# A transformer step on eight cores: the last token tile's projections go between the first attention steps

## The diff under test

Four edits of the order of `plan`.

1. Of the projections loop before the attentions, tile 4 is taken out. Its values blocks go in pairs behind the scores of attention steps 1 and 2, its queries and keys behind those of step 3.
2. The last eight down products of phase 0 no longer stand in one row. Two lie ahead of each of tile 0's four values blocks.
3. In phase 2 the norm sum of tile 1 goes from the end of `out_proj(2)` to behind the first gate product of step (0, 0), and the scaling of tile 1 from step (0, 0) into step (1, 0).
4. A new entry, `table`, lets ScalarE take an Ln of one element ahead of the squares of the last tile.

```
         if sq:
-            norm(*sq)
...
+        if sq and sq != (2, 1):
+            norm(*sq)
...
-          2: {(0, 0): (2, 1), (0, 1): (2, 2, 0), ...
+          2: {(1, 0): (2, 1), (0, 1): (2, 2, 0), ...
...
+                if (ph, g, t, q) == (2, 0, 0, 0):
+                    norm(2, 1)
+                thirds = early or nm == (2, 1)
+                if nm and not todo and not (thirds and q == 3):
+                    scale(*nm, range(3 * q, min(3 * q + 3, NCH)) if thirds else range(2 * q, 2 * q + 2))
...
-        for dc in range(NCH):
+        for dc in range(NCH if ph == 2 else 0):
             down(ph, *pend[0], dc)
...
-        for b in range(4):
+        for b in range(4 if t < 4 else 0):
+            if t == 0:
+                down(0, 10, 4, 2 * b)
+                down(0, 10, 4, 2 * b + 1)
             proj("vn", 0, 4 * t + b)
...
-        proj("qn", 0, t)
-        proj("kn", 0, t)
+        if t < 4:
+            proj("qn", 0, t)
+            proj("kn", 0, t)
...
+    FILL = {1: [("vn", 0, 16), ("vn", 0, 17)], 2: [("vn", 0, 18), ("vn", 0, 19)], 3: [("qn", 0, 4), ("kn", 0, 4)]}
...
         plan.append(("S", s))
         if 0 < i and queue[i - 1].kind == "band":
             plan.append(("mask", queue[i - 1]))
+        if s.no in FILL:
+            fillers(FILL[s.no])
...
     feed_forward(2)
+    plan.append(("table",))
     squares(3, 4)
...
+                elif what == "table":
+                    e.activation(es[:, 0:1], ones_b[:, 0:1], AF.Ln)
```

More of the change, by code:

```diff
@@ L186, in out_proj @@
                 squares(*sq, range(2 * (dc - at0), 2 * (dc - at0) + 4))
-        if sq:
+        if sq and sq != (2, 1):
             norm(*sq)
@@ L276, in feed_forward @@
                         scale(*nm, range(2 * q + i, 2 * q + i + 1))
-                if nm and not todo and not (early and q == 3):
-                    scale(*nm, range(3 * q, min(3 * q + 3, NCH)) if early else range(2 * q, 2 * q + 2))
+                if (ph, g, t, q) == (2, 0, 0, 0):
[3 more added lines that the diff above has]
+                    scale(*nm, range(3 * q, min(3 * q + 3, NCH)) if thirds else range(2 * q, 2 * q + 2))
                 if (ph, g, t) == (0, 0, 0) and q < 2:
```

## What the kernel has to compute

```
def macaron_layer(x, mod, mixer, ...):
    sh1, sc1, gt1, shm, scm, gtm, sh2, sc2, gt2 = (mod[:, i, None, :] for i in range(N_MOD))
    x = x + 0.5 * gt1 * swiglu(modulate(x, norm_ffn1, sh1, sc1), f1_gate, f1_up, f1_down)
    y, aux = mixer(modulate(x, norm_mix, shm, scm))
    x = x + gtm * y
    x = x + 0.5 * gt2 * swiglu(modulate(x, norm_ffn2, sh2, sc2), f2_gate, f2_up, f2_down)
    return x, aux
```

## Where the time went without the edit

| | |
|---|---|
| median of 3 runs | 1963.67 us (1872.36 to 2166.94) |
| the profiled execution | 1876.25 us |
| its span on the slowest core, core 3 | 1874.7 us |
| spans of the 8 cores | 1868.6 to 1874.7 us |
| granted TensorE clock, mean of a core | 0.983 to 0.993 |
| TensorE busy (core 3) | 1790.0 us, 95% |
| VectorE, ScalarE, GpSimd busy | 1174.1, 636.2, 259.1 us |

### One profiled run, no edit

How to read it: one execution, slowest core, us unless ns; L and a number is a source line. 1 busy time by engine, 2 the same in 40 slices (tenths; PEclk the granted TensorE clock), 3 DMA queues, 4 the chain that set the end, 5 groups by cost and what they waited for, 6 DMA issues and landing times.

```text
span 1874.7 us, 30806 instructions; the slowest of 8 cores (1868.6 to 1874.7 us)
## 1 busy us (share of the span) xinstructions
PE 1790.0 (95%) x10123; PEld 813.9 (43%) x10123; DVE 1174.1 (63%) x1683; ACT 636.2 (34%) x937; POOL 259.1 (14%) x259
## 2 busy tenths in 40 slices
PE   1999999999999999999999999999999999999996
PEld 0444444444444344454434444444444444444442
DVE  1456666666667935677763444467766666666688
ACT  3461111111114656676893222254411111111144
POOL 2000000000003200226651000032100000000043
PEclk7999999999999999999999999999999999999998
DMA  9933423234112543542216111351031111111114
GB/s 200 237 58 68 74 51 60 54 57 79 35 35 85 142 100 74 89 103 66 69 46 124 24 28 35 76 127 45 1 68 34 33 25 23 23 34 35 34 46 180
DMA packets 22647, 130.27 MB, mean 69 GB/s; under 512 B 2656, under 2 KB 4448, under 8 KB 13024
## 3 DMA queue, kind: packets, MB, share of 16 engines
q0 software_dynamic: 14112, 83.02, 24.7%
q1 hardware_dynamic: 8384, 45.29, 6.6%
HBM read 178.67 MB, written 23.59 MB: 108 GB/s over the span
## 4 chain that ended last, share of the span: by engine, by line
PE 86%; DMA 4%; DVE 3%; issue 3%; ACT 2%; POOL 1%; DVEq 0%; ACTq 0%; POOLq 0%
PE ps L666 39%; PE ps L619 20%; PE ps L684 19%; PE ps L819 4%; PE ps L774 2%; DMA adas<-w_ada 2%; DMA bias<-bias 1%; DVE tmpn L1050 1%; PE ps L652 1%; DMA wslot<-f2w 1%; DVE xT L1044 1%; DVE xT L1073 1%; ACT hT L912 1%; PE ps L636 1%; PE ps L720 1%
## 5 line engine op out<-in xcount | busy, mean ns | idle before, releaser
L666 PE MATMUL ps<-hT,wslot 128*128 128x512 bf16 x3520 | 832.5, 380 | 4.4 <-ACT hT L912 4.3
L1073 DVE SCALAR_TENSOR_TENSOR xT<-ps,scal,xT 128x512 f32<-128x512 f32 x848 | 597.9, 744 | 199.6 <-PE ps L684 197.2
L666 PEld LDWEIGHTS ps<-hT,wslot 128*128 128x128 bf16 x3520 | 345.3, 98 | 424.8 <-issue 13.8
L684 PE MATMUL ps<-actb,wslot 128*128 128x512 bf16 x1760 | 454.4, 381 | 9.2 <-DVE xT L1073 4.3
L922 ACT ACTIVATE sgb<-ps 128x512 f32<-128x512 f32 x220 | 131.3, 597 | 809.1 <-PE ps L666 808.9
L684 PEld LDWEIGHTS ps<-actb,wslot 128*128 128x128 bf16 x1760 | 169.5, 98 | 221.2 <-issue 25.1
L1062 DVE TENSOR_TENSOR actb<-ps,sgb 128x512 bf16<-128x512 f32 x220 | 152.1, 691 | 164.3 <-PE ps L666 160.9
L619 PE MATMUL ps<-hT,w_g 128*128 128x512 bf16 x640 | 146.1, 382 | 0.0
L1161 DVE TENSOR_TENSOR tmpn<-ps,tmpn 128x512 f32<-128x512 f32 x80 | 55.3, 692 | 121.4 <-PE ps L619 121.4
L912 ACT ACTIVATE hT<-tmpn,scal 128x512 bf16<-128x512 f32 x120 | 82.1, 716 | 69.3 <-DVE tmpn L1050 52.1
L1050 DVE SCALAR_TENSOR_TENSOR tmpn<-xT,scal,rstd 128x512 f32<-128x512 f32 x120 | 94.3, 815 | 15.7 <-ACT rstd L904 14.2
(11 more groups left out here) (122 smaller groups left out, 1248.2 us busy)
## 6 DMA issues: line engine op xcount, KB each, us to landing
adas<-w_ada POOLq DMA_DIRECT2D x17, 1024.0 KB, 8.2
wslot<-f1w POOLq DMA_DIRECT2D x11, 1024.0 KB, 7.8
wslot<-f2w POOLq DMA_DIRECT2D x11, 1024.0 KB, 8.9
scrX<-xT SPq DMA_DIRECT2D x5, 2048.0 KB, 6.7
xT<-scrX SPq DMA_DIRECT2D x5, 2048.0 KB, 15.0
xT<-x_fm POOLq DMA_DIRECT2D x8, 1024.0 KB, 42.1
y_fm<-xT SPq DMA_DIRECT2D x8, 1024.0 KB, 4.0
csT<-c_cs SPq DMA_DIRECT2D x15, 512.0 KB, 3.3
```

The costliest lines, as they stand in the source:

```text
L666: mm = e.matmul(banks[u.b], wv[:, c, j * 128:(j + 1) * 128], hT[:, c, tsl(t)], start=(c == 0), stop=(c == 7))
L684: mm = e.matmul(banks[u.b], wdv[:, j, dc * 128:(dc + 1) * 128], act_in[:, j, :], start=(g1 == groups[0] and j == 0), stop=(g1 == g and j = ...
L1073: e.scalar_tensor_tensor(xT[:, HOME[t], dc, :], banks[u.b], scal[:, ph, 2, dc, kind(t):kind(t) + 1], xT[:, HOME[t], dc, :], ALU.mult, ALU. ...
```

## Measured

The edit hardly moved the run time (-0.2%).

| | before | after |
|---|---|---|
| median of 21 runs each | 1876.16 us | 1871.92 us |
| span of the slowest core, profiled execution | 1874.7 us (core 3) | 1870.2 us (core 6) |
| mean span of the eight cores | 1872.3 us | 1866.1 us |

The ratio is 0.998, 95% interval 0.9972 to 0.9988: faster by 0.2%, far inside the 2% of no change. The prediction said 1870.5. The median of before that stood ahead of the prediction (1963.67) came from three runs, some of them disturbed; the ratio leaves such runs out.

What follows compares the result with a forecast made beforehand. TensorE was busy 1790.0 of 1874.7 us, so only gaps and slow stretches could be won. Core 5, then slowest: 1874.6 - 2.8 - 0 - 2.8 = 1869.0, plus 1.55 gives 1870.5 us; range on record 1862 to 1966.

Steps and rivals of the forecast that it cites:

- Term 1: End of the first feed-forward: down products between values blocks save 4.8 us on core 3, 2.8 where the clock stayed up.
- Term 2: First attention steps: tile 4's blocks fill the waits, saving 2.6 us on core 3 and nothing on core 5.
- the cover is whole, if the bias is there: Attention steps 1 to 4: six blocks, 10.4 us, hide every softmax wait; the bias costs nothing even 2 us late.
- the stores: Before attention step 7: the query copy waits for values blocks 16 and 17 to be stored, leaving TensorE idle 1 to 4 us.
- the sign: First attention steps: VectorE's query copy idle 3 to 6 us, ended by DMA "nv_na", would show the forecast right.
- Term 3: Start of the second feed-forward: moving tile 1's norm sum saves 2.8 us, 1.6 where the clock stayed up.
- three down banks and the four of out_proj absorb it: Second feed-forward, step (1, 0): VectorE falls behind TensorE through tile 1's eight scalings, but the banks absorb the delay.
- the loss of 1.3 us: Start of the second feed-forward: by the skill's 2.66 us per table switch, three switches add 4.1 us; the move loses 1.3.
- Term 4: Tail, one-element Ln before the last squares: saves 0, as the last Ln has no table load ahead of it.

Runs made afterwards that it cites:

- all three waits answered: Changed kernel with cks, cvs behind the first w_qk load, second bias and third w_qk loads later, tile 1's norm sum ending step (0, 0): 1867.67 us, 0.9954.
- only the small loads moved: Changed kernel with the loads cks and cvs issued right behind ckn and cvn, ahead of w_vn and the bias load: 0.9972 of the kernel before.

## Review

### Why the prediction was close in its sum and wrong in a step

**Term 1 was right.** Forecast for core 3: 29.89 - 4.8 = 25.1 us; measured 25.33 on all cores, so 2.5 to 2.9 saved, and 4.6 on core 3. The losses are those walked through: the old wait of 1.6, 0.6 us in the first sum (forecast 0.7), 2.1 in the second (2.0), and the clock stayed up (1.00 in the window above).

**Term 2 failed at "the cover is whole, if the bias is there".** The step checked the bias and the softmax's waits, and not the other thing that step 0 waits for. Before's own order names `d_ck` among them. On core 3 `cks` had landed at B + 13.0 and on core 5 at B + 15.7, against a step 0 moved to B + 12.0, which would have given 1.0 and 3.7 us of wait. The landing, too, was taken from core 3 only (B + 12.3), where core 5 had its bias at B + 14.8. What the runs showed in its place: the wait for `cks` and the slow clock behind it set step 7 (B + 31.0 to 36.1, forecast 31.0 to 33.0). The cover itself held: with `cks` early, TensorE has no wait between steps 0 and 4. The mechanism that the prediction did name, the stores, is real and of about the size given, but holds TensorE up only when this one is gone; in the changed kernel the query copy idles 0.2 to 2.2 us for them, where 3 to 6 had been named as the sign. The shape of the result followed: no gain to the slowest core, 3.0 lost against core 5 of before where 0 was forecast.

**Term 3 was mis-sized.** Forecast 2.8 (1.6 with the clock up); measured 1.2 to 1.5, and 0.1 where the clock had stayed up. The chain on ScalarE was 7.5 us as forecast (from 1246.80 to the end of the second Silu, 1254.28), but it began at E + 3.15 instead of 2.5, since the first gate's last product waits 0.97 us for the last shift. That is most of the way from E + 10.8 to the first down product's 11.67. The other 0.7 are the two short waits at 1263.59 and 1264.80. The first was in the walk (0.3 for GpSimd), but taken to cost nothing. The second contradicts "three down banks and the four of out_proj absorb it": in this stretch VectorE's scalings take 1.25, 0.98 and 1.68 us beside GpSimd's additions, and 0.74 once those have ended:

```profile
1260.75 1.68 DVE L1064 SCALAR_TENSOR_TENSOR tmpn<-xT,scal,rstd 128x512 f32<-128x512 f32 x1
...
1265.90 0.74 DVE L1064 SCALAR_TENSOR_TENSOR tmpn<-xT,scal,rstd 128x512 f32<-128x512 f32 x1
```

The rule of the Trainium skill (ScalarE: Activation LUTs, What ACT_TABLE_LOAD costs) adds a drain to each load. The rows show 1246.80 + 1.28 = 1248.08 and the Silu at 1248.09, no drain, so the loss of 1.3 us worked out from it was rightly set aside; but loads without any drain were enough to take most of the gain.

**Term 4 was right**: zero, with the Ln and without.

**The total** is close in part by luck, for a reason that the terms don't hold. It had 1869.0 us for the slowest span, measured 1870.2. But from core 5 of before to core 6 of after the terms give -2.86 + 3.02 - 1.48 = -1.3 us, where 5.6 were forecast. The rest of the 4.4 comes from outside: J 0.6 later, step 7 to E 1.7 shorter, the end 2.0 shorter. The means over eight cores show 1.5 and 1.1 for the latter two. Most of that comes without any edit of these stretches: the kernel with the down products alone runs the program of before in both of them, and has 519.8 and 605.4 us there in the mean, 0.9 and 0.7 below the kernel before. The kernel with all three waits answered and the one without the one-element Ln, alike but for that Ln, still lie 0.5 and 0.4 apart. Whether such differences come from one execution to the next or from what an edit shifts elsewhere was not told apart. They are not all chance, as the median of 21 runs fell by 4.2 us, but they happened to give back here what Term 2 had lost. Seen in the first stretch is a wait of 0.79 us for a key copy at 797.24 on core 5 of before, which isn't there on core 6 after (nor is the one of 0.85 at 798.74 on core 6 of before, where also the granted clock was 0.95 from 724 to 760, 1.00 after). The rest wasn't traced to a cause, and it stays open.

### What to carry to other kernels

Before moving an engine's work closer to a transfer, read every semaphore that the first moved instruction waits on, with its count, and the landing of each transfer behind it on the core where it is latest. A semaphore that two loads share makes the early reader wait for the late load, and a trace in which the wait was long over doesn't show it. A wait that is taken away can uncover the next one: here `cks`, and then the stores behind the large loads. The repair can make a new one, as for `w_vn` behind the small loads. Only the kernels in which `cks`, the stores and the place of the Ln were all answered lie clear of the changed kernel in the time; answering `w_vn` too made no difference that could be measured (0.9954 and 0.9955). And where a norm's Ln goes between two Silu, its table loads go on the path, so it is better placed behind the last Silu of the step.

### What the runs showed of the hardware

- **Of two neighbouring cores, the one that issues a large load first has it sooner.** In each of the pairs (0, 1), (2, 3), (4, 5), (6, 7) the core that issues its 1690 KB bias load first has it sooner: after, 11.5 to 12.7 us on cores 1, 3, 5 and 7, 14.3 to 15.3 on cores 0, 2, 4 and 6, which issue 1.1 to 2.1 us later. In the kernel with all three waits answered it is 11.6 to 12.2 against 12.8 to 13.3, with the sides exchanged in the first two pairs. In the kernel with only the small loads moved, cores 0 and 1 issue 0.2 us apart, and there the later one has it first (13.7 against 14.8). So it goes by the order of the two issues and not by the core's number, as long as they lie over 1 us apart. That the two slow each other is the likely reading, but no run had one core of a pair idle.
- **A short gap can cost more in clock than in waiting.** With the small loads moved, eight products behind 0.61 us of waiting for `w_vn` took 3.51 us, 1.6 more than at full clock, at a granted clock of 0.52 (core 6); the gap of 1.44 us stood just ahead of it there. In the changed kernel that gap of 1.44 us stands alone on all eight cores, and the clock behind it was 1.00. What told the two apart was not tried.
- **VectorE beside GpSimd.** The same scaling of 128x512, from `xT` and `rstd` in SBUF, took 0.74 us alone and 0.98 to 1.68 us while GpSimd was adding. The additions of down products on VectorE (L1087), which read one operand from a PSUM bank, took 0.73 to 0.75 us in the same stretch. Both are seen side by side in the rows, and were not tried apart.
